# Pairing half a unit of x with its key weights in one load slot, in a decoder block on eight cores

## What was changed

In the first phase a slot holds a half of a unit of x (columns 0 to 1023) beside the matching half of wkb (columns 1024 to 2047), as a unit "xb" filled by two transfers of 512 KB. The slot that a new unit takes is that of the held unit whose last split comes earliest, in place of the oldest. The own rows x_own are issued after the first pair, ahead of the second halves. The load of x_dup is issued after unit 8 in place of unit 9, the eleven small loads are issued one after each of the units 6 to 16 (before: all after unit 9), and VectorE's work on them moves from step 34 to step 42.

```diff
-        UNITS = list(dict.fromkeys((kind, i) for kind, i, h in ORDER))
+        def unit_of(half):
+            kind, i, h = half
+            return ("xb", 2 * i + h) if kind == "wkb" or (kind == "xt" and i < 4) else (kind, i)
+        UNITS = list(dict.fromkeys(unit_of(half) for half in ORDER))
...
+        SPLIT_OF = {u: 1 + max(POS[h] for h in ORDER if unit_of(h) == ki) for ki, u in UNIT.items()}
...
-                BEFORE.append(oldest.pop(0))
+                BEFORE.append(min(held, key=SPLIT_OF.get))
+                held.remove(BEFORE[u])
                 SLOT.append(SLOT[BEFORE[u]])
-            oldest.append(u)
+            held.append(u)
...
             def slot_free(u):
...
-                    sp.wait_ge(s_lo, POS[kind, i, 1] + 1)
-                    if kind == "xt" and i < 4:
-                        sp.wait_ge(s_xsq, 4 * i + 4)
+                    sp.wait_ge(s_lo, SPLIT_OF[old])
+                    if kind == "xb":
+                        sp.wait_ge(s_xsq, 2 * i + 2)
...
-                if u < 2:
-                    sp.dma_start(raw_of(u)[:, 0:1024], SOURCE[kind][i][:, 0:1024]).then_inc(s_first[u], 16)
-                    if u == 1:
-                        for v in range(2):
-                            k, j = UNITS[v]
-                            sp.dma_start(raw_of(v)[:, 1024:2048], SOURCE[k][j][:, 1024:2048]).then_inc(s_raw[v], 16)
+                if kind == "xb":
+                    halves_of = [raw_of(u)[:, 1024 * part:1024 * part + 1024] for part in range(2)]
+                    cols = slice(1024 * (i % 2), 1024 * (i % 2) + 1024)
+                    sp.dma_start(halves_of[0], x_t[i // 2][:, cols]).then_inc(s_first[0] if i == 0 else s_raw[SLOT[u]], 16)
+                    sp.dma_start(halves_of[1], wkb[i // 2][:, cols]).then_inc(s_first[1] if i == 0 else s_raw[SLOT[u]], 16)
+                    if i == 0:
                         sp.dma_start(x_own_f, x_own_t).then_inc(s_own, 16)
...
-                if u == 9:
+                if u == 8:
                     sp.dma_start(x_dup[:, :], x_own).then_inc(s_xdup, 16)
...
+                if 6 <= u < 6 + len(later):
+                    sp.dma_start(*later[u - 6]).then_inc(s_small, 16)
...
-                if n == 34:
+                if n == 42:
                     dve.wait_ge(s_small, 16 * 11)
```

More of the change, by code:

```diff
@@ L155, in build @@
         ORDER = split_order()
-        UNITS = list(dict.fromkeys((kind, i) for kind, i, h in ORDER))
-        SOURCE = {"wq": wq, "wkb": wkb, "wkac": wkac, "wv": wv, "wo": wo, "up": w_up, "down": w_down,
+        def unit_of(half):
+            kind, i, h = half
+            return ("xb", 2 * i + h) if kind == "wkb" or (kind == "xt" and i < 4) else (kind, i)
+        UNITS = list(dict.fromkeys(unit_of(half) for half in ORDER))
+        SOURCE = {"wq": wq, "wkac": wkac, "wv": wv, "wo": wo, "up": w_up, "down": w_down,
                   "xt": x_t, "xk": x_k}
@@ L236, in build @@
         START = {u: RAW_RING + e for e, u in EXTRA_FIRST.items()}
-        SLOT, BEFORE, oldest = [], [], []
+        SLOT, BEFORE, held = [], [], []
         for u in range(len(UNITS) + 1):
@@ L242, in build, with raw_half @@
             else:
-                BEFORE.append(oldest.pop(0))
+                BEFORE.append(min(held, key=SPLIT_OF.get))
+                held.remove(BEFORE[u])
                 SLOT.append(SLOT[BEFORE[u]])
-            oldest.append(u)
-        LOADS = [SLOT[:u + 1].count(SLOT[u]) for u in range(len(SLOT))]
+            held.append(u)
+        DMAS = [0 if u == 0 else 2 if ki[0] == "xb" else 1 for u, ki in enumerate(UNITS)] + [1]
+        LOADS = [sum(n for slot, n in zip(SLOT[:u + 1], DMAS) if slot == SLOT[u]) for u in range(len(SLOT))]
+        def raw_half(half):
+            kind, i, h = half
+            u = UNIT[unit_of(half)]
+            part = h if UNITS[u][0] != "xb" else 0 if kind == "xt" else 1
+            return raw_of(u)[:, 1024 * part:1024 * part + 1024]
         def raw_of(u):
@@ L428, in slot_free @@
                     kind, i = UNITS[old]
-                    sp.wait_ge(s_lo, POS[kind, i, 1] + 1)
-                    if kind == "xt" and i < 4:
-                        sp.wait_ge(s_xsq, 4 * i + 4)
+                    sp.wait_ge(s_lo, SPLIT_OF[old])
+                    if kind == "xb":
+                        sp.wait_ge(s_xsq, 2 * i + 2)
+            later = [(gm, g_mlp), (gs, g_sub), (tab[0:32, :], table), (tab[32:34, :], row_kind), (onehot, bucket_rows),
+                     (keep[:, :], keep_in), (drop[:, :], drop_in)]
+            later += [(lam_v[:, n, :], v.to_broadcast([P, 64])) for n, v in enumerate((lam_q1, lam_k1, lam_q2, lam_k2))]
             for u, (kind, i) in enumerate(UNITS):
@@ L444, in _ @@
                 slot_free(u)
-                if u < 2:
-                    sp.dma_start(raw_of(u)[:, 0:1024], SOURCE[kind][i][:, 0:1024]).then_inc(s_first[u], 16)
-                    if u == 1:
-                        for v in range(2):
-                            k, j = UNITS[v]
-                            sp.dma_start(raw_of(v)[:, 1024:2048], SOURCE[k][j][:, 1024:2048]).then_inc(s_raw[v], 16)
+                if kind == "xb":
[4 more added lines that the diff above has]
+                    if i == 0:
                         sp.dma_start(x_own_f, x_own_t).then_inc(s_own, 16)
-                    continue
-                sp.dma_start(raw_of(u), SOURCE[kind][i % 4 if kind in ("xt", "xk") else i])\
-                    .then_inc(s_raw[SLOT[u]], 16)
-                if u == 9:
+                else:
+                    sp.dma_start(raw_of(u), SOURCE[kind][i % 4 if kind in ("xt", "xk") else i])\
+                        .then_inc(s_raw[SLOT[u]], 16)
+                if u == 8:
                     sp.dma_start(x_dup[:, :], x_own).then_inc(s_xdup, 16)
[L458 to L466, removed]
+                if 6 <= u < 6 + len(later):
+                    sp.dma_start(*later[u - 6]).then_inc(s_small, 16)
             slot_free(G_FIN)
@@ L490, in _ @@
             for fb in range(NK):
-                u = UNIT["xt", fb // 4]
+                u = UNIT["xb", fb // 2]
                 if fb < 2:
@@ L495, in _ @@
                     pool.wait_ge(s_raw[SLOT[u]], 16 * LOADS[u])
-                rows = raw_of(u)[:, SEQ * (fb % 4):SEQ * (fb % 4) + SEQ]
+                rows = raw_of(u)[:, SEQ * (fb % 2):SEQ * (fb % 2) + SEQ]
                 if fb >= 2:
@@ L518, in split @@
                     done[0] += 1
-                    u = UNIT[kind, i]
-                    if u < 2 and h == 0:
-                        act.wait_ge(s_first[u], 16)
+                    u = UNIT[unit_of(half)]
+                    if u == 0:
+                        act.wait_ge(s_first[0 if kind == "xt" else 1], 16)
                     else:
                         act.wait_ge(s_raw[SLOT[u]], 16 * LOADS[u])
-                    src = raw_of(u)[:, 1024 * h:1024 * h + 1024]
+                    src = raw_half(half)
                     parts, replaced = parts_of(half)
@@ L831, in split @@
                     done[0] += 1
-                    src = raw_of(UNIT[kind, i])[:, 1024 * h:1024 * h + 1024]
+                    src = raw_half(half)
                     dve.wait_ge(s_hi, done[0])
```

## The program it belongs to

```python
def reference(x, w_in, w_out, ..., g_final):       # x (1, 512, 2048), float32, one layer
    h = rmsnorm(x, g_attn)
    proj = h @ w_in                                 # (2048, 6144): q, k, v of 16 heads
    part_a, part_b, part_c = jnp.split(proj, [split_a, split_b], axis=-1)
    ...
    out_a = dilated_attention(qa, ka, va, table_a)                        # 6 heads
    out_b = diff_attention(qb, kb, vb, table_b, lam, lam_init, g_sub)     # 4 heads
    out_c = stick_breaking_attention(qc, kc, vc)                          # 6 heads
    x = x + jnp.concatenate([out_a, out_b, out_c], axis=-1) @ w_out
    h = rmsnorm(x, g_mlp)
    x = x + jnp.square(jax.nn.relu(h @ w_up)) @ w_down                    # w_up (2048, 8192)
    return rmsnorm(x, g_final)
```

## The kernel as it stood

| | before |
|---|---|
| time, median of 3 runs (lowest, highest) | 809.4 us (807.91, 822.88) |
| the profiled execution's own time | its span, 819.1 us (core 5, the slowest; the cores span 795.4 to 819.1) |
| busy share: TensorE, its weight load, VectorE, ScalarE, GpSimd | 85%, 66%, 78%, 67%, 12% |
| data moved, mean rate | 227.71 MB, 278 GB/s |
| chain that ended last, by engine | PE 40%, DMA 35%, DVE 16%, ACT 5%, issue 3% |
| granted TensorE clock, mean of cores 0 to 3 and of 4 to 7 | 0.952 and 0.914 |

### Profiler output for the unedited kernel

The page is one execution under the profiler, slowest core; times in us unless marked ns, Lnnn a source line. Parts: engine busy times, 40 slices in busy tenths (PEclk is TensorE's granted clock), DMA queues, the critical chain, the costliest instruction groups (busy, mean ns, idle before and its releaser), DMA issues.

```text
span 819.1 us, 9203 instructions; the slowest of 8 cores (795.4 to 819.1 us)
## 1 busy us (share of the span) xinstructions
PE 695.8 (85%) x3282; PEld 538.5 (66%) x3282; DVE 637.7 (78%) x709; ACT 550.0 (67%) x748; POOL 99.5 (12%) x92
## 2 busy tenths in 40 slices
PE   2869999999999889998888899987877877778775
PEld 2646779999999879897556666654444544445442
DVE  3968976448755688887988899987887877777776
ACT  2737546557955577676776799877776777676674
POOL 7426612222422000000000000000000000000000
PEclk9987887668876999999996999999999999999998
DMA  8987893947552577678898999999999999999992
GB/s 255 332 265 266 269 305 114 272 118 238 167 154 103 194 257 278 238 267 272 278 333 304 327 342 342 344 323 345 345 345 327 344 343 345 327 340 341 344 348 69
DMA packets 33889, 227.71 MB, mean 278 GB/s; under 512 B 4932, under 2 KB 4932, under 8 KB 6772
## 3 DMA queue, kind: packets, MB, share of 16 engines
q1 hardware_dynamic: 32888, 225.24, 81.6%
q10 hardware_dynamic: 956, 1.89, 1.3%
HBM read 226.53 MB, written 0.58 MB: 277 GB/s over the span
## 4 chain that ended last, share of the span: by engine, by line
PE 40%; DMA 35%; DVE 16%; ACT 5%; issue 3%; SPq 1%; ACTq 0%; POOLq 0%; POOL 0%; DVEq 0%
PE bank L1169 39%; DMA work<-w_down 19%; DMA work<-w_up 11%; DVE w_parts L844 10%; DMA raw<-wq 4%; ACT w_parts L536 3%; DMA raw<-wkb 1%; DVE x_parts L844 1%; DVE x_parts L840 1%; ACT x_parts L536 1%; DVE probs_hi L844 0%; DVE work L1113 0%; SPq L451 0%; DVE carried_ring L1052 0%; DVE hidden L1123 0%
## 5 line engine op out<-in xcount | busy, mean ns | idle before, releaser
L844 DVE TENSOR_TENSOR w_parts<-raw,w_parts 128x1024 fp32r<-128x1024 f32 x258 | 318.0, 1267 | 60.8 <-ACT w_parts L536 60.4
L536 ACT ACTIVATE w_parts<-raw 128x1024 fp32r<-128x1024 f32 x258 | 262.5, 1054 | 97.7 <-DMA raw<-w_down 28.7
L1169 PE MATMUL bank<-w_parts,own_stationary 128*128 128x512 f32 x768 | 229.6, 437 | 56.5 <-DVE w_parts L844 55.4
L1169 PEld LDWEIGHTS bank<-w_parts,own_stationary 128*128 128x128 f32 x768 | 142.6, 202 | 138.9 <-DVE w_parts L844 113.8
L1169 PE MATMUL bank<-w_parts,hidden 128*128 128x512 f32 x512 | 147.7, 421 | 31.7 <-DVE w_parts L844 28.5
L844 DVE TENSOR_TENSOR w_parts<-work,w_parts 128x1024 fp32r<-128x1024 f32 x118 | 139.9, 1219 | 21.7 <-ACT w_parts L536 21.3
L1169 PEld LDWEIGHTS bank<-w_parts,hidden 128*128 128x128 f32 x512 | 88.3, 190 | 85.4 <-DVE w_parts L844 71.1
L536 ACT ACTIVATE w_parts<-work 128x1024 fp32r<-128x1024 f32 x118 | 120.3, 1053 | 34.4 <-DMA work<-w_down 16.5
L1169 PE MATMUL bank<-carried_ring,x_parts 128*128 128x384 f32 (+3 forms) x384 | 72.3, 352 | 0.0
L1169 PEld LDWEIGHTS bank<-carried_ring,x_parts 128*128 128x128 f32 x384 | 70.4, 247 | 0.0
L1169 PE MATMUL bank<-probs_hi,x_parts 128*128 128x512 f32 (+3 forms) x256 | 62.8, 318 | 3.8 <-DVE x_parts L844 3.8
(11 more groups left out here) (171 smaller groups left out, 628.5 us busy)
## 6 DMA issues: line engine op xcount, KB each, us to landing
raw<-w_up SPq DMA_DIRECT2D x41, 1024.0 KB, 30.0
raw<-w_down SPq DMA_DIRECT2D x41, 1024.0 KB, 29.9
work<-w_up SPq DMA_DIRECT2D x23, 1024.0 KB, 29.9
work<-w_down SPq DMA_DIRECT2D x23, 1024.0 KB, 30.0
raw<-wq SPq DMA_DIRECT2D x16, 1024.0 KB, 16.8
raw<-wv SPq DMA_DIRECT2D x12, 1024.0 KB, 5.8
raw<-x_t SPq DMA_DIRECT2D x11, 1024.0 KB, 12.6
raw<-wkac SPq DMA_DIRECT2D x10, 1024.0 KB, 12.3
```

Source lines behind the costliest of these rows:

```text
L536: nc.scalar.activation(dst, src, ACT.Copy).then_inc(s_hi, 1)
L844: nc.vector.tensor_tensor(lo, src, hi.bitcast(F32), ALU.subtract).then_inc(s_lo, 1)
L1169: return nc.tensor.matmul(o, a, b, start=start, stop=True, skip_group_check=True)
```

## Expected

The prediction took late loads to bound the first phase, leaving TensorE idle 14.3 us; 14.3 - 4 (VectorE) - 3 (clock) = about 7 us gained, all reaching the end: 802 us, within 794 to 809 us.

## Measured

The kernel now needs 1.8% more time.

The change made the kernel slower. In the first comparison it took 1.018 times the time of the kernel before (95% interval 1.010 to 1.027; medians 826.93 and 816.14 us). In a later comparison the ratio was 1.010 (1.004 to 1.016; 817.87 against 809.72 us). The medians are of all executions, the ratios of those alone in which no die ran slower at a lower granted clock than the other. In the profiles of the first comparison the granted clock stood at 0.81 over long stretches between 40 and 200 us, on cores 4 to 7 of the kernel before and on all cores of the changed one; in the profiles of the experiments, the changed kernel's own among them, it did not. So the mechanism is read from the first phase and from the later comparison.

A forecast was written before the change was run, and what follows sets the result against it.

The forecast's parts named there:

- the same bytes: In the first phase, the change was claimed to move no more or fewer bytes than before; no time was charged.
- as nothing: Small loads spread out and sixteen half-size transfers in the load queue: claimed to cost only queue time, counted as nothing.
- forecast gain of 7 us: First phase: what is left of TensorE's 14.3 us idle after taking off 4 and 3 us, about 7 us.
- the queue's standing still: First-phase load queue: stops of 27.9 us for GpSimd's squares and 23.8 and 23.7 us for splits make loads late.
- TensorE's 5.5 us: First phase: the longest of TensorE's ten waits for low parts of weights, 14.3 us in all.
- That the pauses go because the slots are free sooner: First phase: paired slots free after one step and two squares, loads nearly without a stop, most of 14.3 us goes.
- What VectorE takes off, 4 us: Near the end of the first phase VectorE is nearly always busy, its low parts no faster: 4 us off the gain.
- The 3 us for the clock: First phase: TensorE with fewer pauses may run more of eight matmul groups slower, 0.86 us each: 3 us off.
- That the phase's gain or loss reaches the end: Behind the first phase: TensorE works without pause until about 262 us, so the whole gain should reach the end.
- The counter-case: Lower clock in the score stage and spread loads delaying a weight: gives back 7 us and 3 more, 812 us.

## Looking back

### Why the prediction was wrong

**The main cause: each pair is read as 4 KB out of every 8 KB of HBM, in both of its transfers.** Prepared so that the same two transfers of 512 KB read one piece each, with nothing else altered, the kernel took 805.98 us against 817.87 us for the change as it is, in the same comparison with 809.72 us for the kernel before. A 4 KB packet took 191 ns instead of 294, a pair of 1 MB came 3.27 us behind the load ahead of it instead of 5.47, and the first phase ended at 118.4 us instead of 129.9. The stride is not the whole cause: in the kernel before with its units cut in two, each transfer also read 4 KB out of every 8 KB, but the other 4 KB of the same rows followed in the next transfer. There a packet took 235 ns, and the kernel lost nothing (808.01 us, 1.0001 times). In the changed kernel both transfers of a pair read the same half of their rows, and the other half comes a pair later. What in the memory makes the difference is open; the addresses were not varied by themselves. The Trainium skill, "DMA: Bandwidth & Descriptors", section "Latency and other measured facts", gives lower copy rates for row pitches of 512 KiB to 8 MiB and advises padding the pitch or laying tiles out contiguously. The pitch here is 8 KB, and no run here has one of those; the contiguous layout removed the loss here too.

**The step that failed.** The prediction moved "the same bytes" and counted the sixteen half-size transfers as time of the load queue alone, "as nothing". That term measured about 15 us of the DMA stream: 2.2 us for each of seven pairs. Some 12 us reached the kernel's time (817.87 against 805.98 us with contiguous halves, where the earlier first pair is about 2 us of it) and turned a forecast gain of 7 us into a loss of 8 us (817.87 against 809.72 us). The other 4 us of the miss belong to the gain itself, which was smaller than forecast even with cheap transfers (below).

The profile before had a hint: over the window from 20 to 100 us the DMA engines were already 86% busy, so the phase had little slack for dearer transfers. The prediction read the queue's standing still as idle DMA. On core 5 of the kernel before that was wrong in the first long stop and right in a later one. From 10.4 to 25.4 us no load was issued, and the DMA engines were busy throughout. From 65.5 to 82.5 us none was issued either; there the last load landed at 81.7 us and the next at 88.9 us, and the DMA share fell to 0.59 (columns: start:end and length in us; busy us and instructions of TensorE, its weight load, VectorE, ScalarE and GpSimd; granted clock, DMA share, GB/s):

```profile
10.00:20.00 10.00, 5.26 (x14) 4.19 (x15) 6.56 (x4) 1.57 (x2) 8.58 (x6) 1.00 1.03 371
20.00:30.00 10.00, 7.19 (x28) 4.57 (x27) 9.42 (x10) 9.39 (x11) 0.00 (x0) 0.97 1.00 337
...
80.00:90.00 10.00, 10.00 (x39) 8.32 (x39) 8.83 (x14) 5.35 (x7) 1.02 (x1) 0.81 0.59 183
```

The longest pause had another reason still. On the same core ScalarE's longest wait for wq, 10.3 of the 28.7 us, stood just ahead of TensorE's 5.5 us:

```profile
55.57 2.00 ACT L536 ACTIVATE w_parts<-raw 128x1024 fp32r<-128x1024 f32 x2 [10.32 <-DMA raw<-wq]
```

That wq had been issued at 40.5 us, behind the eleven small loads, which held the queue from 28.0 us on. It was not a slot that it waited for.

**That the pauses go because the slots are free sooner: half right.** Read on the slowest core of each profile, the load queue's wait for GpSimd's squares fell from 27.9 to 14.6 us and ScalarE's for wq from 28.7 to 12.0 us. But TensorE's wait for low parts did not fall: 14.3 us before, 15.6 us and, on the slowest core of a second profile, 25.8 us after. The wait only moved, from wq to the pairs.

**What VectorE takes off, 4 us: probably too small.** With the dear transfers replaced by rows of 8 KB the kernel was level with the kernel before, 1.0007 times (0.998 to 1.0035), where 7 us less were forecast; with contiguous halves it was at 0.9973 (0.9945 to 1.0001), about 2 us less. The first phase ended at 123.9 and 118.4 us, against 123.2 us before; about 2 us of the second figure are the earlier first pair, and the rest of the difference between the two is open. A pair wakes GpSimd's squares and VectorE's split at the same moment, and VectorE's low part of 512 columns of x, 0.75 us undisturbed, took 1.42 us in the mean of the first phase with the 8 KB rows, against 1.11 us before. The low parts of wq went the other way, from 1.54 to 1.41 us. The squares slow VectorE in both kernels, and with pairs they slow other instructions: x and the key weights took 7.8 us more in the phase, wq 4.8 us less, and the durations of all of VectorE's instructions summed to 98.7 us instead of 95.4. With all but 8 columns of the squares left out, this sum fell to 74.3 us and the first phase ended 9.8 us sooner, at 0.9885 times the kernel before. This shows that VectorE working beside GpSimd sets much of the pace there; that the extra 3.3 us ate the forecast gain is an inference. The Trainium skill, "SBUF — State Buffer", section "SBUF: two separate sides", says that VectorE and GpSimd share one port pair as an exclusive lock, so that an instruction of VectorE with two SBUF inputs and one of GpSimd that reads SBUF exclude each other. The trace agrees: the low part of x, which has two SBUF inputs, took 0.75 us alone and up to 1.78 us beside GpSimd.

**The 3 us for the clock: not what decided.** The 6.47 us for 24 matmuls, from which this term was worked out, stood in a stretch at a granted clock of 0.81 that only cores 4 to 7 of the kernel before had; on core 1 of the same execution the group at 82 us took 5.61 us. In the first profile of the changed kernel the groups took 6.47 us, as feared. In its second profile, without the stretches at 0.81, they took 5.61 us at 68 us, and the kernel was still 1.0% slower:

```profile
68.20 5.61 PE L1182 MATMUL bank<-x_parts,probs_lo 128*128 128x512 f32 x24
```

The 0.8 points between the two comparisons may be this clock; their intervals overlap, and no run isolates it.

**That the phase's gain or loss reaches the end: right here.** Between the changed kernel and the one with contiguous halves the phase ends 11.5 us apart and the cores' spans 12.2 us in the mean (808.8 and 796.6 us).

**The counter-case** of the prediction, 812 us by a lower clock in the score stage and small loads that delay a weight, came nearer in time, but by other causes. The loss stood in a profile without a stretch at 0.81. With the small loads together again, the changed kernel took 1.011 times the kernel before, no better than spread.

### What to carry to other kernels

When a load is cut in halves, look at what each half reads in HBM and not only at its size: prepare the parts as arrays of their own, or join them in rows as they lie in the slot. A queue that waits for slots is not yet an idle DMA; compare the DMA share and the GB/s of the same window before counting its waits as gain. Data that two engines read on arrival make them collide on arrival; if one is VectorE near its limit and the other GpSimd, let them read at different times (not tried here; the run without the squares shows only that 9.8 us of the phase hang on them).

### What the runs showed of the hardware

- Rows of 4 KB are not dear by themselves. In one piece a 4 KB packet took 191 ns in the mean, as 4 KB out of every 8 KB 290 ns. Where the other 4 KB of the same rows followed in the next transfer (the kernel before with its units cut in two) it took 235 ns, and the kernel lost nothing (1.0001, 0.9965 to 1.0037).
- The small loads are dearer in the stream than their bytes. In the kernel before, eleven of them, 0.28 MB in all, stood between two large loads, and the next wq landed 10.9 us behind the large load ahead of it, where two wq in a row are 2.9 us apart: 8 us for loads whose packets kept the 16 engines busy about 1.3 us. Spread out they still seem to cost: with the pairs as 8 KB rows, two wq in a row, several of them with a small load between, landed 3.7 us apart in the mean. No run here leaves them out.
